# The residual stream enters the experts' output banks by identity products, and the gate is applied pair by pair

**Profile.** One profiled execution on the slowest core, in us unless ns is written; L12 is line 12 of the kernel. 1 busy time (PEld: TensorE's weight loads), 2 busy tenths in 40 slices (PEclk: granted clock), 3 DMA queues, 4 the chain that ended last, 5 costly groups with the idle time before them and its releaser, 6 DMA issues.

```text
span 1419.3 us, 16337 instructions
## 1 busy us (share of the span) xinstructions
PE 1273.6 (90%) x6222; PEld 895.4 (63%) x6222; DVE 754.3 (53%) x1463; ACT 476.0 (34%) x781; POOL 25.1 (2%) x60
## 2 busy tenths in 40 slices
PE   5979999999996889999985997679999999999995
PEld 4877888876774767888864986563544444445442
DVE  3775877776757567777865898631112112111113
ACT  4424444444534334444443643321111111111111
POOL 0000000000000000000003000000000000000000
PEclk9989999999996589999997999859999999999998
DMA  7347766644430237677523310398999999999992
GB/s 264 120 142 298 260 249 237 236 178 149 151 138 1 89 124 291 238 251 258 201 93 115 119 60 0 132 402 346 431 427 432 427 432 429 430 432 428 432 427 118
DMA packets 112988, 354.42 MB, mean 250 GB/s; under 512 B 6730, under 2 KB 62723, under 8 KB 96546
## 3 DMA queue, kind: packets, MB, share of 16 engines
q1 hardware_dynamic: 106594, 328.48, 59.0%
q0 software_dynamic: 6336, 25.17, 4.5%
HBM read 352.58 MB, written 1.05 MB: 249 GB/s over the span
## 4 chain that ended last, share of the span: by engine, by line
PE 69%; DVE 16%; DMA 9%; ACT 3%; issue 1%; SPq 1%; DVEq 0%; ACTq 0%
PE ps L397 13%; PE ps L399 13%; PE ps L398 13%; PE ps L2420 12%; PE ps L2449 6%; DVE xn L2062 4%; PE ps L2409 3%; DMA dense_weights<-in_moe_w_up 2%; DMA second_expert<-in_moe_w_up 2%; DMA third_gate_up<-in_moe_w_up 2%; DVE w_lo L371 2%; DMA dense_weights<-in_moe_w_down 2%; DMA dense_weights<-in_ev_w_in 1%; PE ps L914 1%; PE ps L2458 1%
## 5 line engine op out<-in xcount | busy, mean ns | idle before, releaser
L371 DVE TENSOR_TENSOR w_lo<-dense_weights,w_hi 128x1024 fp32r<-128x1024 f32 (+1 forms) x228 | 272.4, 1210 | 130.3 <-ACT w_hi L366 129.9
L366 ACT CAST w_hi<-dense_weights 128x1024 fp32r<-128x1024 f32 (+1 forms) x228 | 234.3, 1041 | 275.9 <-PE ps L399 244.9
L397 PE MATMUL ps<-w_hi,xT_lo 128*128 128x512 f32 (+1 forms) x624 | 252.0, 404 | 30.2 <-DVE xT_lo L2097 9.4
L398 PE MATMUL ps<-w_lo,xT_hi 128*128 128x512 f32 (+1 forms) x624 | 247.0, 396 | 0.0
L399 PE MATMUL ps<-w_hi,xT_hi 128*128 128x512 f32 (+1 forms) x624 | 246.8, 395 | 0.0
L397 PEld LDWEIGHTS ps<-w_hi,xT_lo 128*128 128x128 f32 x624 | 121.0, 194 | 60.1 <-issue 15.8
L399 PEld LDWEIGHTS ps<-w_hi,xT_hi 128*128 128x128 f32 x624 | 120.7, 193 | 25.7
L398 PEld LDWEIGHTS ps<-w_lo,xT_hi 128*128 128x128 f32 x624 | 121.1, 194 | 24.3 <-issue 0.2
L2552 DVE SCALAR_TENSOR_TENSOR ge_y_lo<-ps,ms,ge_y_hi 128x512 fp32r<-128x512 f32 x32 | 24.0, 751 | 177.7 <-ACT ge_y_hi L2497 177.7
L2558 DVE SCALAR_TENSOR_TENSOR cmask<-ge_th,ps 128x256 f32<-128x256 f32 x32 | 13.5, 422 | 177.6 <-ACT ge_th L2504 177.6
L2504 ACT ACTIVATE ge_th<-ps 128x256 f32<-128x256 f32 x32 | 12.3, 385 | 217.0 <-PE ps L2420 217.0
(11 more groups left out here) (381 smaller groups left out, 1770.9 us busy)
## 6 DMA issues: line engine op xcount, KB each, us to landing
ada_w<-in_ada_w POOLq DMA_DIRECT2D x12, 2048.0 KB, 11.9
dense_weights<-in_w_gate SPq DMA_DIRECT2D x22, 1024.0 KB, 7.1
dense_weights<-in_w_up SPq DMA_DIRECT2D x22, 1024.0 KB, 9.3
dense_weights<-in_w_down SPq DMA_DIRECT2D x22, 1024.0 KB, 5.0
dense_weights<-in_moe_w_gate SPq DMA_DIRECT2D x11, 2048.0 KB, 20.8
dense_weights<-in_moe_w_up SPq DMA_DIRECT2D x11, 2048.0 KB, 25.2
dense_weights<-in_moe_w_down SPq DMA_DIRECT2D x11, 2048.0 KB, 21.4
second_expert<-in_moe_w_gate SPq DMA_DIRECT2D x11, 2048.0 KB, 20.5
```

The source lines that it names most:

```text
L366: act.copy(split_view(w_hi, name, i, j), piece(name, i, j)).then_inc(hi_ready, 1)
L371: dve.tensor_tensor(split_view(w_lo, name, i, j), piece(name, i, j), split_view(w_hi, name, i, j).bitcast(F32), ALU.subtract).then_inc(pie ...
L397: pe.matmul(out, left[1], right[0], start=start, stop=False)
L398: pe.matmul(out, left[0], right[1], start=False, stop=False)
```

**Old kernel.**

- time, median of 3 runs: 1420.76 us (1415.39 to 1420.82)
- the profiled execution: 1421.12 us, span 1419.3 us
- TensorE busy / weight loads / VectorE / ScalarE: 90% / 63% / 53% / 34% of the span
- TensorE's waits of the experts stage for weights: 0.3 us (gate and up, 6 times in all 1.6 us), down 2.6 us in two
- first gate and up products of the stage begin: 954.9 us
- last pair: its last gate and up products end: 1393.4 us
- last pair: the turn of the hidden rows begins: 1394.8 us
- last pair: down products begin / end: 1396.35 / 1403.4 us
- last give-back ends: 1406.2 us
- squares begin / the root begins: 1408.95 / 1411.46 us
- last store issued: 1415.0 us

**Computes.**

```python
        h = rmsnorm_2(x, norm_ffn_g[i]) * (1 + sc2) + sh2
        x = x + g2 * hier_moe(h, moe_w_rg[i], moe_b_rg[i], moe_w_re[i], moe_b_re[i],
                              moe_w_gate[i], moe_w_up[i], moe_w_down[i])
    return rmsnorm_2(x, final_g)
...
        hid = jax.nn.silu(xb @ w_gate[e]) * (xb @ w_up[e])
        return hid @ w_down[e]
```

**Change tried.**

- The stream `h` is added to the four output banks by products with the identity matrix (`residual`), one for each bank, ahead of the first give-back (in the second pair). The banks are then the new stream itself.
- The gate g2 is put on each pair's outputs: VectorE multiplies banks 0 and 1 by `g_bc[:, 1]` into a new tile `ge_y`, and the high and low parts are made from that tile.
- Multiplying the four banks by the gate and adding them to `h` at the end falls away. The final norm reads the banks: squares by halves of 512 columns, two sums for each token added, the products with the gain from PSUM.
- The give-back of the pair before stands in the last pair where it stands in all others.
- The down products go by halves of the hidden rows outside and halves of the columns inside. The last expert's down weights come in two transfers of half the hidden rows, and the second is waited for between them.
- In the other branch, for a crowded expert, which is not run with these inputs, the gate stays at the end and the stream is then put to the banks by the same products (not shown).

```diff
@@ -270,6 +270,7 @@
         ge_hid = g_v[:].rearrange("p (e f) -> p e f", e=2)
         ge_hidT = g_mh[:].rearrange("p (e c n) -> p e c n", e=2, c=2)
         ge_gate = ms[:, 32:33]
+        ge_y = hnT[:, 0:4, :].rearrange("p k s -> p (k s)").rearrange("p (n d) -> p n d", n=2)
         ge_a = cmask[:, 2 * T * EXPERTS:]
         place = cmask[:, 0:T * EXPERTS].rearrange("p (t e) -> p t e", t=T)
         places = cols_b[:, P - PLACES:P]
@@ -448,6 +449,9 @@
         def wait_down(eng, e, it):
 
             eng.wait_ge(down_landed[e % TILES], per_round(16 * (e // TILES + 1), it, 32))
+
+        def wait_last_half(eng):
+            eng.wait_ge(down_landed[EXPERTS % TILES], 16 * (EXPERTS // TILES + 1))
 
         q_up_rows = [g_bc[:, k, 0:HEADS * QK] for k in range(2)] + [part_b("od_up", 1)[:, 0:HEADS * QK]]
 
@@ -592,7 +596,14 @@
                 next_gate_up(e, None)
                 next_gate_up(e + 1, None)
                 next_down(e, None)
-                next_down(e + 1, None)
+                if e + 1 < EXPERTS - 1:
+                    next_down(e + 1, None)
+
+            e = EXPERTS - 1
+            sp.wait_ge(down_used, (e - TILES) // 2 + 1)
+            for half in range(2):
+                sp.dma_start(down_of(e).rearrange("p (h c) d -> p h c d", c=2)[:, half], d[:, e, half]
+                             ).then_inc(down_landed[(e + half) % TILES], 16)
             sp.wait_ge(gu_used, EXPERTS - 2)
             final.load(sp)
 
@@ -2376,6 +2395,11 @@
                 self.over = sem("ge_over")
                 self.all_tokens = AllTokens(self)
 
+            @staticmethod
+            def residual(pe, t, n, whole):
+
+                return pe.matmul(ps[:, 4 + 2 * t + n, :], ident[:], h[:, t, n * 512:(n + 1) * 512], start=True, stop=whole)
+
             def either(self, eng, gathered, dense):
 
                 many = eng.value_load(crowded[0:1, 0:1], min_val=0, max_val=1)
@@ -2442,20 +2466,27 @@
                     for e in range(2):
                         wait_down(pe, 2 * p + e, it)
                     pe.wait_ge(self.copied, at(2 * p + 2, it, 2))
-                    for n in range(2):
-                        for f in range(HALVES):
+                    for f in range(HALVES):
+                        if f == 1 and p == self.PAIRS - 1:
+                            wait_last_half(pe)
+                        for n in range(2):
                             for c in range(2):
                                 for e in range(2):
                                     last = pe.matmul(ps[e * PLACES:(e + 1) * PLACES, n, :], ge_hidT[:, e, c, f * PLACES:(f + 1) * PLACES],
                                                      down_rows(2 * p + e, 2 * f + c)[:, n * 512:(n + 1) * 512],
                                                      start=(f == 0 and c == 0), stop=(f == HALVES - 1 and c == 1))
-                        last.then_inc(self.half_down if n == 0 else down_used, 1)
+                            if f == HALVES - 1:
+                                last.then_inc(self.half_down if n == 0 else down_used, 1)
 
                 def give_back(p, it):
+                    if p == 0:
+                        for n in range(2):
+                            for t in range(T):
+                                self.residual(pe, t, n, False)
                     for n in range(2):
                         pe.wait_ge(self.y, at(2 * p + n + 1, it, 2))
                         for t in range(T):
-                            pe.matmul(ps[:, 4 + 2 * t + n, :], ge_selT[:, t], ge_y_lo[:, n], start=(p == 0), stop=False)
+                            pe.matmul(ps[:, 4 + 2 * t + n, :], ge_selT[:, t], ge_y_lo[:, n], start=False, stop=False)
                             last = pe.matmul(ps[:, 4 + 2 * t + n, :], ge_selT[:, t], ge_y_hi[:, n],
                                              start=False, stop=(p == self.PAIRS - 1))
                         if n == 0 and p == self.PAIRS - 1:
@@ -2463,13 +2494,10 @@
                     last.then_inc(self.given, 1)
 
                 def step(p, it):
-                    final_pair = p == self.PAIRS - 1
-                    if final_pair:
-                        give_back(p - 1, it)
                     gate_up(p, it, 0)
                     turn_shares(p, it)
                     gate_up(p, it, 1)
-                    if p > 0 and not final_pair:
+                    if p > 0:
                         give_back(p - 1, it)
                     turn(p, it)
                     if p < self.PAIRS - 1:
@@ -2492,9 +2520,9 @@
 
                 def y_high(p, it):
 
-                    for n, made in enumerate((self.half_down, down_used)):
-                        act.wait_ge(made, at(p + 1, it, 1))
-                        act.activation(ge_y_hi[:, n], ps[:, n, :], ACT.Copy, scale=ge_gate).then_inc(self.y_high, 1)
+                    for n in range(2):
+                        act.wait_ge(self.gated, at(2 * p + n + 1, it, 2))
+                        act.activation(ge_y_hi[:, n], ge_y[:, n], ACT.Copy, scale=ge_gate).then_inc(self.y_high, 1)
 
                 def step(p, it):
                     if p > 0:
@@ -2547,9 +2575,12 @@
                     dve.tensor_scalar(ge_selT[:], ge_shareT[:], 0.0, None, ALU.is_gt)
 
                 def y_low(p, it):
+                    for n, made in enumerate((self.half_down, down_used)):
+                        dve.wait_ge(made, at(p + 1, it, 1))
+                        dve.tensor_tensor(ge_y[:, n], ps[:, n, :], g_bc[:, 1, n * 512:(n + 1) * 512], ALU.mult).then_inc(self.gated, 1)
                     for n in range(2):
                         dve.wait_ge(self.y_high, at(2 * p + n + 1, it, 2))
-                        dve.scalar_tensor_tensor(out=ge_y_lo[:, n], in0=ps[:, n, :], scalar=ge_gate, in1=ge_y_hi[:, n].bitcast(F32),
+                        dve.scalar_tensor_tensor(out=ge_y_lo[:, n], in0=ge_y[:, n], scalar=ge_gate, in1=ge_y_hi[:, n].bitcast(F32),
                                                  op0=ALU.mult, op1=ALU.subtract).then_inc(self.y, 1)
 
                 def hidden(p, it, e):
@@ -2579,21 +2610,15 @@
                     shares(0, None)
                     self.pairs(dve, step)
                     y_low(self.PAIRS - 1, None)
-                    dve.wait_ge(self.half_given, 1)
-                    through_gate(lambda: dve.wait_ge(self.given, self.PAIRS))
-
-                def through_gate(wait_rest=None):
+
+                def through_gate():
 
                     for half in range(2):
                         cut = slice(half * 512, (half + 1) * 512)
-                        if half == 1 and wait_rest is not None:
-                            wait_rest()
                         for t in range(T):
                             dve.tensor_tensor(xn[:, t, cut], ps[:, 4 + 2 * t + half, :], g_bc[:, 1, cut], ALU.mult).then_inc(self.gated, 1)
                             dve.wait_ge(self.gated, T * half + t + 1)
-                            ins = dve.tensor_tensor(h[:, t, cut], h[:, t, cut], xn[:, t, cut], ALU.add)
-                            if half == 1:
-                                ins.then_inc(self.over, 1)
+                            dve.tensor_tensor(h[:, t, cut], h[:, t, cut], xn[:, t, cut], ALU.add).then_inc(self.over, 1)
 
                 def dense():
                     self.all_tokens.dve(dve)
@@ -2611,25 +2636,27 @@
                 sp.dma_start(f_bc, a["final_g_2"].partition_broadcast(P)).then_inc(self.f_landed, 16)
 
             def act(self, act):
-                for t in range(T):
-                    act.wait_ge(moe.over, t + 1)
-                    act.activation(xn[:, t], h[:, t], ACT.Square, scale=float(D) ** -0.5,
-                                   accum_out=ms[:, t:t + 1]).then_inc(self.squares, 1)
-
-
+                for half, (given, count) in enumerate(((moe.half_given, 1), (moe.given, moe.PAIRS))):
+                    act.wait_ge(given, count)
+                    for t in range(T):
+                        act.activation(h[:, t, half * 512:(half + 1) * 512], ps[:, 4 + 2 * t + half, :], ACT.Square, scale=float(D) ** -0.5,
+                                       accum_out=ms[:, T * half + t:T * half + t + 1]).then_inc(self.squares, 1)
                 act.wait_ge(self.rstd, 1)
-                act.wait_ge(self.gained, 1)
+                act.wait_ge(self.gained, 2)
                 act.activation(xn[:, 0], xn[:, 0], ACT.Copy, scale=rs[:, 0:1]).then_inc(self.made[0], 1)
 
             def dve(self, dve, own):
                 dve.wait_ge(self.f_landed, 16)
-                dve.wait_ge(self.squares, 1)
-                dve.tensor_tensor(xn[:, 0], h[:, 0], f_bc, ALU.mult).then_inc(self.gained, 1)
-                dve.wait_ge(self.squares, T)
+                for half in range(2):
+                    cut = slice(half * 512, (half + 1) * 512)
+                    dve.wait_ge(self.squares, T * half + 1)
```

(15 more changed lines are left out.)

**Effect.** New time over old: 0.9961, so close to no change.

The changed kernel took 1412.77 us (median of 9 runs, 1410.01 to 1416.42), the kernel before 1417.89 us (9 runs, 1415.10 to 1423.13). The ratio is 0.9961 with a 95% interval of 0.9942 to 0.9979, which is 5.5 us less, between 3.0 and 8.2 us. Its profiled execution spans 1411.7 us against 1419.3 us.

What follows compares the result with a forecast made beforehand. The weight stream sets the pace until a transfer ending at 1328.6 us, then TensorE's own work. The root comes 4.3 us earlier, 2.2 from the order and 2.1 from the tail: 1416.5 us, range 1412 to 1421.

Steps and rivals of the forecast that it cites:

- The order gains 2.7 us in front and pays 0.5 us back: Last pair: its products begin at once, 2.7 us sooner; the give-back behind them costs about 0.5 us; 2.2 us gained.
- The tail gains 2.1 us: Between the last gated product and the first root operation: eight operations on h and xn go, 2.1 us gained.
- The terms given: Tail: 6.5 us stretch, against one gate product 0.7 us, four half-bank squares about 0.8 us each, two sums 0.2 us.
- The identity products cost 3.6 us and are absorbed: Second pair: four products of 512 columns cost about 3.6 us, absorbed where TensorE later waits for weights.
- The two halves of the last down rows gain nothing: Last down products: stream full until about 1391 us, products start at about 1394, so the halves gain nothing.
- The stream, not TensorE, sets the last pair: Last pair: 2.2 us waited for at last weights, 3.6 us not absorbed, giving 1422.3 us; slower by over 0.5%: 0.04.

**Why the prediction was right.**

It forecast 4.3 us less; measured were 5.5 us less by ratio (3.0 to 8.2). In the profiled executions the stretch from the first gate and up products of the pair before the last to the first root operation fell by 5.3 us, from 62.8 to 57.5 us. The absolute 1416.5 us was 3.7 us above the median after. It started from a three-run median of 1420.76 us, while nine runs gave 1417.89 us for the kernel before; that accounts for 2.9 us of the difference.

**The main cause** is two savings behind the last wait for weights, where TensorE and then ScalarE and VectorE set the end. The give-back no longer stands ahead of the last pair's products: 2.6 us, shown by the kernel before with that order alone (52.15 against 54.8 us from the first gate and up products of the pair before the last to the end of the last down products). The gate and the addition at the end are gone: 2.7 us, shown by the stretch from the last down product to the first root operation, 5.3 us in every kernel with that part of the change and 8.0 us in both without it, whatever the order. The first stretch ends, and the second begins, in these lines of the kernel before:

```profile
1394.83 0.76 PE ps L2438 x4
...
1396.35 7.10 PE ps L2449 x32
...
1403.47 0.69 ACT ge_y_hi L2497
...
1404.19 0.75 DVE ge_y_lo L2552
```

The two savings add up only with the new order. In the changed kernel with the give-back put back ahead of the last pair, the first of these stretches was 57.2 us instead of 54.8 us: 0.85 us more between the down products of the pair before and the last pair, as all eight products of the give-back then stood behind the gate products, and 1.6 us by a halved clock. The two stretches together were 62.6 us there, next to nothing under the 62.8 us of the kernel before.

- *The order gains 2.7 us in front and pays 0.5 us back.* The step held, with 2.6 us for 2.2. In front it was 2.9 us (the last pair's first product came 30.22 us after that of the pair before, and now 27.36 us). Only 0.2 us was paid back: the down products began 17.5 us after the last pair's first product before and 17.7 us after. The give-back took 2.05 us in place of a wait of 1.45 us for the hidden rows, but the turn right behind it took 0.48 us, where behind idle time it had taken 0.76 us.
- *The tail gains 2.1 us.* The gain was 2.7 us and its direction held, but the nearness of the number is partly luck. The terms given (6.5 us less 0.7, 3.2 and 0.2) leave 2.4 us, not 2.1; two of them were mis-sized, and one term was left out. The gate product was put at 0.7 us more; it cost nothing, since it stands where ScalarE's high part stood: the give-back's first released product came 1.4 us behind the down products (1398.56 to 1399.99), and before VectorE had the second low part 1.5 us behind them (1403.44 to 1404.94). Four squares of half a row were put at 3.2 us; they took 2.4 us (1401.23 to 1403.65), because ScalarE's next square starts beside the accumulator read of the last (lines below). Left out were the first four products of the give-back, 1.2 us (1399.99 to 1401.23), which now stand ahead of the squares; before, they ran beside ScalarE and VectorE. So 2.4 + 0.7 + 0.8 - 1.2 gives the 2.7 us. ScalarE's first two squares in the changed kernel:

```profile
1401.23 0.60 ACT L2642 ACTIVATE h<-ps 128x512 f32<-128x512 f32 x1 [1.19 <-PE ps L2490]
1401.72 0.19 ACT L2642 ACTIVATION_READ_ACCUMULATOR h<-ps 128x1 f32 x1
1401.82 0.59 ACT L2642 ACTIVATE h<-ps 128x512 f32<-128x512 f32 x1
```

- *The identity products cost 3.6 us and are absorbed.* They took 3.63 us and pushed TensorE back by 3.4 us for six pairs; then the waits for weights, which begin in the eighth and ninth pairs of the kernel before, took that up. With the products moved to the last pair, the stretch up to the pair before the last was 394.2 us against 394.3 us, and the last stretch to the end of the down products 3.4 us longer. The Trainium skill, "FP8 and Floating Point Precision", section "TensorE Precision Notes", says that a true FP32 product takes four passes through the array; the trace agrees with the price: four passes of 512 columns at 2.4 GHz are 0.85 us a product and 3.4 us for four, as an estimate, and 3.63 us were measured at a granted clock of 1.00. The give-back's products, of 512 columns too but from operands in the rounded format fp32r, took 0.23 us each behind the first.
- *The two halves of the last down rows gain nothing.* With the last down weights in one transfer the stretch to the end of the down products was 52.15 us as well. The halves have a side effect that the prediction did not look at. The down products go by halves of the hidden rows outside to serve the two transfers, and so the first half of the columns is complete 1.7 us before the last down product ends (1396.87 and 1398.56), where before it was complete 3.4 us ahead (1400.04 and 1403.44). VectorE then multiplies both halves by the gate before it makes the first low part, at 1399.28 us, though ScalarE had that half's high part ready at 1398.3 us. The old loop order together with the low part ahead of the second gate product might take the first four products of the give-back out of the tail again; no run tries it.
- *The stream, not TensorE, sets the last pair* (the way to a slower kernel). It did not: no wait for weights stands behind 1328.63 us before or behind 1326.38 us after. The transfers of the changed kernel from 1300 to 1411.7 us in 40 slices of 2.8 us, busy in tenths, show when the last weights were in:

```profile
DMA  9999999999999999999999999999999810000026
```

The stream ends at about 1390 us; the down products begin at 1391.46 us. In the kernel before, the last weights were issued at 1376.24 us and took 15.8 us, so they were in at about 1392 us, and the down products began at 1396.35 us. What is left is under 2 us, and a kernel that cut TensorE's last pair by much more would meet the last weights; there the halves could begin to pay, which no run here tries.

What stays open: in timed runs the order alone does not clear the noise (0.9971 to 1.0002), with the order put back they do not either (0.9970 to 1.0004), and the split of the 5.3 us in two parts rests on single traces, which agree to 0.1 us where the same code runs.

**What to carry to other kernels.**

Find the last instruction that waits for the stream, and put work that has no fixed place ahead of it: here 3.6 us of products cost nothing in the second of sixteen pairs and 3.4 us in the last. Behind that point every operation of the chain counts in full, so a sum that a chain of VectorE operations makes at the end is worth moving into PSUM early, even by fp32 identity products. When two savings stand behind each other on one chain, test each without the other: of the 2.7 us of the shorter tail, 0.85 us was lost again ahead of the last pair without the new order, and 1.6 us to the clock in the one execution profiled. Where two executions differ ahead of the change, compare stretches between two instructions of the same trace, not spans.

**What the runs showed of the hardware.**

- A halved clock after short gaps. With the order put back, TensorE idled 1.47 and 0.77 us with 0.76 us of work between, and then ran 3.4 us at 0.51 of full speed (1.2 of 2.4 GHz), which added 1.6 us to the down products. The kernel before has the same two gaps, at 1394.83 and 1396.35 us, and kept the full clock there: its granted clock was 1.00 from 1396.3 to 1403.4 us, and its down products took 7.10 us. So the gaps alone do not decide it, and what does is open. The Trainium skill, "TensorE: Matmul & The Clock Gate", section "What's actually happening", names the same two levels.
- The same code at different granted clocks: 0.64 and 0.73 from 425 to 500 us, and a scatter of 5.6 us in when the convolution layer ended and the experts' stage could begin, over six executions. That is as much as the change gains, and enough to leave single parts of it undecided after nine or ten timed runs of each.
